# The hand-overs of a two-layer decoder trunk: first half block by block, chunk steps interleaved, late halves taken from PSUM

## The edit

- TensorE runs the first half of the next product's three blocks one block after the other; only the first block takes its chunks as they come. The second half still goes chunk by chunk through the three blocks, but (but for the last hand-over) in the order 5, 6, 7, 0 to 4, and the sums for the pre-norm stand earlier in it.
- VectorE runs the update of the next chunk, the addition of this one and the low part of the one before, in turn; the low parts of the weights (`split_block`) come behind the first half's chunks, the last one behind the second half's.
- At u = 0 and 2 ScalarE squares the last three blocks straight from PSUM, and VectorE reads the late halves from PSUM in `update`; at u = 1 three reads of late halves stand between the chunks (`LATE_AT`).
- GpSimd adds two of the three late squares to the sum (`add_halves`), and `post_total` has one matmul for the third where it had three; it stands one or two chunks earlier.
- The squares of the new residual have other buffers.

The diff, cut:

```diff
+LATE_FIRST = (5, 6, 7, 0, 1, 2, 3, 4)
+LATE_AT = (1, 3, 5)
+
+
+def half_order(u, h):
+    return LATE_FIRST if h and u < 3 else range(DC)
+
+
+def from_psum(u, h, k):
+    return h == 1 and u % 2 == 0 and k < 3
+
+
+def normed_at(u, h, k):
+
+    at = [(v, g, j) for v in range(4) for g in range(2) for j in range(DC)]
+    return sum(not from_psum(*t) for t in at if t <= (u, h, k))
...
+            with ExitStack() as s2:
+                sqx_mix = [sb_in(s2, f"sqx_mix{i}", [P, DC, HALF]) for i in range(2)]
...
-            sqx = [sb_in(s, f"sqx{i}", [P, DC, HALF]) for i in range(2)]
+            sqx_mlp = [sb_in(s, f"sqx_mlp{i}", [P, DC, HALF]) for i in range(2)]
+            sqx = [sqx_mix, sqx_mlp, sqx_mix]
...
+            def add_halves(u):
+
+                pool.wait_ge(sq_added, ADDED * (POST[u] + 1))
+                for h in range(2):
+                    for i in range(2):
+                        pool.wait_ge(half_squared, 6 * u + 3 * h + i + 1)
+                        if i:
+                            pool.wait_ge(half_added, 4 * u + 2 * h + i)
+                        nc.gpsimd.tensor_tensor(ssum[:, part(u, h)], ssum[:, part(u, h)], sqy[:, i, part(u, h)], ALU.add)\
+                            .then_inc(half_added, 1)
...
             def square_last(u, h, i):
 
-                if h == 0:
-                    act.wait_ge(half_read, 6 * u + i + 1)
+                if u % 2:
+                    if h == 0:
+                        act.wait_ge(half_read, 6 * u + i + 1)
+                    else:
+                        act.wait_ge(blk_read, read_at(G_LAST[u] + 5 + i) + 1)
+                    src = y[:, 5 + i, part(u, h)]
                 else:
-                    act.wait_ge(blk_read, read_at(G_LAST[u] + 5 + i) + 1)
-                nc.scalar.activation(sqy[:, i, part(u, h)], y[:, 5 + i, part(u, h)], ACT.Square).then_inc(half_squared, 1)
+                    if h == 0:
+                        act.wait_ge(half_mm, 6 * u + i + 1)
+                    else:
+                        act.wait_ge(blk_mm, read_at(G_LAST[u] + 5 + i) + 1)
+                    src = ps[:, last_bank(u, 5 + i) + h, 0:width(u)]
+                nc.scalar.activation(sqy[:, i, part(u, h)], src, ACT.Square).then_inc(half_squared, 1)
...
             def boundary(u, row):
 
...
                 for i in range(3):
                     square_last(u, 0, i)
                 post_inverse(u, 0)
+                for k in range(2):
+                    round_half(u, 0, k, row)
                 square_last(u, 1, 0)
+                for k in range(2, 4):
+                    round_half(u, 0, k, row)
+                square_last(u, 1, 1)
                 round_block(g)
-                for c in range(2):
-                    round_half(u, 0, c, row)
-                square_last(u, 1, 1)
+                for k in range(4, 6):
+                    round_half(u, 0, k, row)
+                if u % 2 == 0:
+                    square_last(u, 1, 2)
+                round_half(u, 0, 6, row)
+                if u % 2:
+                    square_last(u, 1, 2)
+                round_half(u, 0, 7, row)
+                post_inverse(u, 1)
                 round_block(g + 1)
-                round_half(u, 0, 2, row)
-                square_last(u, 1, 2)
-                for c in range(3, 8):
-                    round_half(u, 0, c, row)
-                post_inverse(u, 1)
+                for k in range(2):
+                    round_half(u, 1, k, row)
                 round_block(g + 2)
-                for c in range(6):
-                    round_half(u, 1, c, row)
+                for k in range(2, 5):
+                    round_half(u, 1, k, row)
                 pre_move(u, 0)
-                for c in range(6, 8):
-                    round_half(u, 1, c, row)
+                for k in range(5, 8):
+                    round_half(u, 1, k, row)
                 pre_inverse(u, 0)
                 pre_move(u, 1)
                 pre_inverse(u, 1)
...
+                    dve.wait_ge(half_squared, 6 * u + 3 * h + i + 1)
                     nc.vector.tensor_copy(dst, src).then_inc(done, 1)
...
+            def update(u, h, k, row):
+
+                c, cols = half_order(u, h)[k], part(u, h)
+                if k == 0:
                     dve.wait_ge(norm_inverse, 4 * u + h + 1)
-                nc.vector.scalar_tensor_tensor(y[:, c, cols], y[:, c, cols], gain[:, row + c:row + c + 1], rstd_post[:, cols],
-                                               ALU.mult, ALU.mult).then_inc(y_normed, 1)
-
-            def add_update(u, h, c):
-
-                cols = part(u, h)
-                dve.wait_ge(y_normed, 16 * u + 8 * h + c + 1)
+                if from_psum(u, h, k):
+                    dve.wait_ge(blk_mm, read_at(G_LAST[u] + c) + 1)
+                    nc.vector.scalar_tensor_tensor(y[:, c, cols], ps[:, last_bank(u, c) + 1, 0:width(u)], gain[:, row + c:row + c + 1],
+                                                   rstd_post[:, cols], ALU.mult, ALU.mult).then_inc(blk_read, 1)
+                else:
+                    nc.vector.scalar_tensor_tensor(y[:, c, cols], y[:, c, cols], gain[:, row + c:row + c + 1], rstd_post[:, cols],
+                                                   ALU.mult, ALU.mult).then_inc(y_normed, 1)
+
+            def add_update(u, h, k):
+
+                c, cols = half_order(u, h)[k], part(u, h)
+                if from_psum(u, h, k):
+                    dve.wait_ge(blk_read, read_at(G_LAST[u] + c) + 1)
+                else:
+                    dve.wait_ge(y_normed, normed_at(u, h, k))
                 nc.vector.tensor_tensor(x[:, c, cols], x[:, c, cols], y[:, c, cols], ALU.add).then_inc(x_updated, 1)
...
-            def next_inputs(u, h, cs, row_out, row_in):
-
-                for c in cs:
-                    update(u, h, c, row_out)
-                    add_update(u, h, c)
-                    if c:
-                        split_half(u, h, c - 1, row_in)
-                    if c == DC - 1:
-                        split_half(u, h, c, row_in)
+            def next_inputs(u, h, row_out, row_in):
+
+                update(u, h, 0, row_out)
+                for k in range(DC):
+                    if k < DC - 1:
+                        update(u, h, k + 1, row_out)
+                    add_update(u, h, k)
+                    if k:
+                        split_half(u, h, k - 1, row_in)
+                    if u % 2 and h == 0 and k in LATE_AT:
+                        last_half(u, 1, LATE_AT.index(k))
+                split_half(u, h, DC - 1, row_in)
 
             def boundary(u, row_out, row_in):
 
                 g = G_LAST[u] + 5 + SPLIT
                 for i in range(3):
                     last_half(u, 0, i)
-                last_half(u, 1, 0)
+                next_inputs(u, 0, row_out, row_in)
                 split_block(g)
-                next_inputs(u, 0, range(0, 2), row_out, row_in)
-                last_half(u, 1, 1)
                 split_block(g + 1)
-                next_inputs(u, 0, range(2, 3), row_out, row_in)
-                last_half(u, 1, 2)
-                next_inputs(u, 0, range(3, 8), row_out, row_in)
+                next_inputs(u, 1, row_out, row_in)
                 split_block(g + 2)
...
+                pe.wait_ge(half_added, 4 * u + 2 * h + 2)
                 pe.wait_ge(half_squared, 6 * u + 3 * h + 3)
                 if u:
                     pe.wait_ge(norm_root, 4 * u - 1 + h)
                 if u == 2:
                     pe.wait_ge(st_ready, GH)
                 nc.tensor.matmul(ps[:, 6 + h, 0:w], ones[:], ssum[:, part(u, h)], start=True, stop=False)
-                for i in range(3):
-                    last = nc.tensor.matmul(ps[:, 6 + h, 0:w], ones[:], sqy[:, i, part(u, h)], start=False, stop=(i == 2))
-                last.then_inc(post_summed, 1)
+                nc.tensor.matmul(ps[:, 6 + h, 0:w], ones[:], sqy[:, 2, part(u, h)], start=False, stop=True).then_inc(post_summed, 1)
...
-                        if i == 0 and c == 4:
+                        if i == 0 and c == 2 + u % 2:
                             post_total(u, 0)
...
             def next_blocks(u):
 
                 g = G_NEXT[u]
+
+                def chunk_product(h, i, c):
+                    return half_chunk(ps[:, next_bank(u, i) + h, 0:width(u)], g + i, c, (act_hi, act_lo), part(u, h), half_order(u, h))
+
+                pe.wait_ge(half_read, 6 * u + 3)
                 for i in range(3):
                     pe.wait_ge(w_split, g + i + 1)
-                for h in range(2):
-                    if h == 0:
-                        pe.wait_ge(half_read, 6 * u + 3)
-                    else:
-                        pe.wait_ge(blk_read, read_at(G_LAST[u] + 7) + 1)
                     for c in range(DC):
-                        if h == 0 and c == 3:
-                            post_total(u, 1)
-                        if h == 1 and c == 6:
-                            pre_total(u, 0)
```

(76 more changed lines are left out.)

## The computation

```python
for i in range(DEPTH):
    ...
    xp = xp + rmsnorm(mp, norm_post_mix[i])
    xp = xp + rmsnorm(sq_relu_mlp(rmsnorm(xp, norm_pre_mlp[i]), mlp_w_up[i], mlp_w_down[i]), norm_post_mlp[i])
    # the sample tokens xs likewise

def rmsnorm(x, w):
    y = x * rsqrt(mean(x * x, axis=-1) + EPS)
    return y * w

def sq_relu_mlp(h, w_up, w_down):
    return square(relu(h @ w_up)) @ w_down
```

## The kernel as it stood

| quantity | value |
|---|---|
| time, median of 3 runs | 1479.57 us (1479.23 to 1480.83) |
| the profiled execution: its time, its span | 1480.23 us, 1478.6 us |
| TensorE matmul busy | 1415.3 us (96%), 11605 matmuls |
| VectorE busy | 694.5 us (47%) |
| ScalarE busy | 495.4 us (34%) |
| GpSimd busy | 307.4 us (21%) |
| share of the chain that ended last | TensorE 89%, VectorE 5%, ScalarE 3% |
| mean granted TensorE clock | 0.985 of full speed |

### One profiled run, no edit

How to read it: one execution, slowest core, us unless ns; L and a number is a source line. 1 busy time by engine, 2 the same in 40 slices (tenths; PEclk the granted TensorE clock), 3 DMA queues, 4 the chain that set the end, 5 groups by cost and what they waited for, 6 DMA issues and landing times.

```text
span 1478.6 us, 28959 instructions
## 1 busy us (share of the span) xinstructions
PE 1415.3 (96%) x11605; PEld 1292.7 (87%) x11605; DVE 694.5 (47%) x1128; ACT 495.4 (34%) x954; POOL 307.4 (21%) x268
## 2 busy tenths in 40 slices
PE   8999997899999999999998999999999999999997
PEld 7656665689899999999997887889989999999996
DVE  5457676434633433434356545545463343343434
ACT  5355562324421212212245333434352122221222
POOL 2210014010420502404310000001042050240530
PEclk9999997899999999999999999999999999999999
DMA  8400022222223222232223333222223323223321
GB/s 244 119 8 1 1 63 74 75 87 58 86 86 86 85 86 84 86 85 84 88 58 89 90 104 112 78 90 74 70 72 90 94 86 88 85 85 86 86 70 61
DMA packets 203905, 120.27 MB, mean 81 GB/s; under 512 B 13990, under 2 KB 199616, under 8 KB 203808
## 3 DMA queue, kind: packets, MB, share of 16 engines
q1 hardware_dynamic: 197776, 104.74, 24.8%
q0 software_dynamic: 6032, 14.17, 3.0%
HBM read 111.30 MB, written 7.59 MB: 80 GB/s over the span
## 4 chain that ended last, share of the span: by engine, by line
PE 89%; DVE 5%; ACT 3%; issue 2%; DMA 1%; SPq 0%; DVEq 0%; ACTq 0%
PE ps L1880 61%; PE ps L1943 8%; PE ps L2100 2%; PE ps L2136 1%; PE ps L2083 1%; PE ps L2259 1%; PE ps L2194 1%; DVE stat L1485 1%; PE ps L2119 1%; PE ps L1904 1%; PE ps L1921 1%; PE ps L2277 1%; ACT w_hi L828 1%; PE ps L2085 1%; PE ps L2431 1%
## 5 line engine op out<-in xcount | busy, mean ns | idle before, releaser
L828 ACT CAST w_hi<-w_raw 128x1024 fp32r<-128x1024 f32 x172 | 180.2, 1049 | 677.6 <-PE ps L1880 647.8
L1880 PE MATMUL ps<-act_hi,w_hi 128*128 128x280 f32 (+1 forms) x1408 | 296.8, 292 | 7.4 <-DVE relu L1628 3.9
L1880 PE MATMUL ps<-act_hi,w_lo 128*128 128x280 f32 (+1 forms) x1408 | 294.9, 291 | 0.0
L1880 PE MATMUL ps<-act_lo,w_hi 128*128 128x280 f32 (+1 forms) x1408 | 293.9, 290 | 0.0
L1302 DVE TENSOR_TENSOR w_lo<-w_raw,w_hi 128x1024 fp32r<-128x1024 f32 x172 | 254.9, 1484 | 75.1 <-ACT w_hi L828 75.0
L1880 PEld LDWEIGHTS ps<-act_hi,w_hi 128*128 128x128 f32 x1408 | 222.6, 188 | 13.9 <-issue 12.7
L1880 PEld LDWEIGHTS ps<-act_hi,w_lo 128*128 128x128 f32 x1408 | 223.7, 189 | 0.0
L1880 PEld LDWEIGHTS ps<-act_lo,w_hi 128*128 128x128 f32 x1408 | 222.5, 189 | 0.0
L1880 PE MATMUL ps<-h_hi,w_lo 128*128 128x280 f32 (+1 forms) x928 | 193.7, 290 | 0.0
L1880 PE MATMUL ps<-h_hi,w_hi 128*128 128x280 f32 (+1 forms) x928 | 192.9, 289 | 0.0
L1880 PE MATMUL ps<-h_lo,w_hi 128*128 128x280 f32 (+1 forms) x928 | 192.8, 289 | 0.0
(11 more groups left out here) (327 smaller groups left out, 1885.0 us busy)
## 6 DMA issues: line engine op xcount, KB each, us to landing
w_raw<-in_mlp_w_up_dram SPq DMA_DIRECT2D x64, 512.0 KB, 4.1
w_raw<-in_mlp_w_down_dram SPq DMA_DIRECT2D x64, 512.0 KB, 3.8
w_raw<-in_gla_w_in_dram SPq DMA_DIRECT2D x24, 512.0 KB, 3.8
pg_ckv<-in_cache_ckv_dram SPq DMA_DIRECT2D x64, 128.0 KB, 2.5
w_raw<-in_mla_w_o_dram SPq DMA_DIRECT2D x8, 512.0 KB, 4.3
sts<-in_state_gla_dram POOLq DMA_DIRECT2D x4, 1024.0 KB, 6.5
out_dram<-sts POOLq DMA_DIRECT2D x4, 1024.0 KB, 5.1
w_raw<-in_gla_w_o_dram SPq DMA_DIRECT2D x8, 512.0 KB, 3.9
```

The lines of the kernel that those rows point to most:

```text
L828: nc.scalar.copy(w_hi[slot(g)][:], w_raw[raw_slot(g)][:]).then_inc(w_rounded, 1)
L1880: last = nc.tensor.matmul(out[:, h, 0:n], w[:, c, :], a[:, c, t0 + n * h:t0 + n * h + n], start=(c == 0 and k == 0), stop=(c == DC - 1 and ...
```

## On the chip

The changed kernel takes 1457.55 us (median of 4 runs, 1455.9 to 1458.6) against 1480.2 us before (1479.23 to 1481.5): 22.65 us less. The profiled execution took 1455.9 us, with a span of 1454.2 us and a mean granted TensorE clock of 0.992.

What follows compares the result with a forecast made beforehand. TensorE was taken to bound the kernel (96% busy). Savings of about 5 us at the first and third hand-overs, 4.5 at the second and 1 at the end sum to 15.5 us, giving 1464.0 us, range 1457 to 1472.

Steps and rivals of the forecast that it cites:

- the sum for the length of a hand-over: First hand-over: VectorE's chain ends near 375.2, TensorE needs about 5.5 us more, so it ends near 380.7 rather than 385.1.
- The main cause: At each hand-over's start: weight splits behind the first half and a shorter sum let VectorE's first update start about 4.8 us earlier.
- The chunk's price: VectorE in the hand-over: each 128x280 chunk costs 0.50 + 0.45 + 0.50 = 1.45 us, sixteen chunks 23.2 us.
- What ends the second half: Hand-over's end: VectorE's chain ends near 375.2, with about 5.5 us of TensorE behind it, against 1.9 before.
- The low clock: First block of each hand-over: TensorE is only trickle-fed, so 1 us is allowed for a low clock.
- The wait for the relu: Hand-over's end: with the total before the last two chunks, about 1.5 us of the 2.0 us wait goes.
- the end of the kernel: After the last product: the shorter sum saves 1 us.
- The rival: First-half product: trickle holds the clock low, 7 us per hand-over, with stalls ending near 1488 us; slower given 0.06.
- The sums and late halves: Hand-over's start: two of the sum's three square matmuls go to GpSimd, 0.95 us, within the 4.8 us earlier first update.

## Afterwards

### Why the prediction was right in direction and too small in size

Forecast were 1464.0 us, 1457 to 1472, that is 15.5 us less; measured were 1457.55 us against 1480.2 us, 22.65 us less. (From the 1479.57 us that the forecast started from, the measured ratio of 0.9841 gives 1456.0 us, just below its range.) The step that failed is the sum for the length of a hand-over: it priced VectorE's chunks too high, took VectorE for the engine that ends the second half, and added 1 us for a low clock that did not come.

- **The main cause holds, as one half of a pair.** The forecast was that VectorE's first update would start 4.8 us earlier, with the weights' low parts behind the chunks and a shorter sum; the trace has it 17.4 us after the start of the late halves (the last three blocks' second token half on TensorE) before the change and 12.2 us after it, 5.2 us earlier. What the forecast did not see is that this is worth nothing without the other new order. With the low parts put back ahead of the chunks the kernel took 1479.1 us, and with TensorE's first half put back to chunk by chunk 1481.4 us, beside 1481.0 us before the change: either one undone loses all, or all but 1.9 us, of the gain. With both undone it took 1470.4 us. So the main cause is the pair, at about 12 of the 22.7 us; the other parts kept 10.6 us without it. Low parts behind the chunks give VectorE its early start, and a first half taken block by block needs only one block's weights to begin, and gives TensorE work while VectorE does the low parts.
- **The chunk's price was mis-sized.** The forecast added three durations, 0.50 + 0.45 + 0.50 = 1.45 us, 23.2 us for sixteen chunks. They overlap: starts lie 1.33 us apart in the old order and 1.21 us with the steps in turn, 19.4 us for sixteen. The end of VectorE's chain was forecast 39.6 us after the late halves' start (375.2 less 335.64) and came at 36.4 us (367.72 less 331.33). Undoing the steps in turn alone cost 3.5 us.
- **What ends the second half was wrong.** The forecast had VectorE's chain set it, with 5.5 us of TensorE behind. In the trace TensorE runs from the second block's start, at 24.4 us, to 42.8 us without a wait for it; VectorE had finished the last chunk's low part 6.4 us earlier. The forecast's end of the hand-over, 45.1 us from its start, was 2.2 us too late for these two reasons: in its own terms (first update, eight chunks, one weight split) the second block would start at 25.5 us, so by this estimate 1.1 us lie ahead of that start and 1.1 us behind it.
- **A reading of the kernel before was off as well,** though the sum did not use it: 383.2 us, called the end of VectorE's chain, is where TensorE starts its last nine matmuls. VectorE's last low part ended at 381.1 us, with 4.0 us of TensorE behind it and not 1.9:

```profile
380.58 0.51 DVE L1343 SCALAR_TENSOR_TENSOR act_lo<-x,gain,act_hi 128x280 fp32r<-128x280 f32 x1 [0.18 <-ACT act_hi L873]
```

- **The low clock was not paid.** An allowance of 1 us at each hand-over, for a clock lowered while TensorE is fed in trickles, was not needed: the granted clock was 1.00 through all three hand-overs, where it had been 0.69 from 360 to 363 us before the change. TensorE still had late halves to do while the first chunks came. The higher clock is itself a part of the gain that the forecast had no term for: by an estimate from the clock's stretches before the change it gives back up to 1.7 us at each hand-over. No run took the clock alone out of the kernel before, so how much of the gain it makes is not shown.
- **The wait for the relu** (TensorE's restart on the next product, which waits until VectorE has read the first finished block) fell less than forecast: from the hand-over's last matmul to the restart it was 1.96 us before (385.12 to 387.08) and 1.05 us after (374.14 to 375.19), 0.9 us less where 1.5 were forecast.
- **Together:** 2.2 us for the end, 1 us for the clock and 0.6 us the other way make the difference between the 5 us forecast for the first hand-over and the 7.6 us measured. The second gave 5.6 us for 4.5, the third 7.5 for 5, the end of the kernel 0.9 for 1; the two later hand-overs were not taken apart in this way.
- **The rival** (a clock held low by the trickle) did not happen in the changed kernel, but with the low parts ahead of the chunks it did: the clock fell to 0.50 while three matmuls came at a time, and stayed there into the second block. With idle matmuls that held it at 1.00 that kernel took 1478.2 us instead of 1479.1, so even there the low clock was a small part of the loss, about 2 us at the first hand-over. The Trainium skill, "TensorE: Matmul & The Clock Gate", section "HAM oscillation — how this bites in real kernels", describes a kernel of thin matmuls that run at half clock after each wait for data, and advises a loop order that keeps the engine fed; these traces agree, with 0.50 in one order and 1.00 in the other.

The sums and late halves, which the forecast counted within the first update's earlier start and 1 us at the end, were worth 7.1 us when they alone were put back (1465.7 us): the first update came 1.7 us later, and three copies stood in VectorE's chain. Left open is the 1.5 us by which the time between the hand-overs grew; all of it lies in the gated attention after the second one, a stage that took 244.8 to 247.4 us in the eight traces, kernels with long and short hand-overs mixed.

### What to carry to other kernels

Where one engine prepares inputs for another, move everything that the first few steps don't need behind them, and change the consumer's order with it so that it can begin with what is there: here neither half paid without the other. Price a run of short instructions by starts in the trace, not by the sum of durations, and put another chunk's step between an instruction and the one that waits for it. Then look for which engine ends each half of the stage: here VectorE paced the first block, and TensorE alone set the end.

### What the runs showed of the hardware

- A VectorE addition that waits for the update just before it started 0.54 us after that update's start (128x280, f32); behind an update of another chunk it started after 0.42 us. The Trainium skill, "VectorE: DVE Perf Modes", section "The DRAIN you can't avoid", says that a semaphore after each of eight copies cost nothing extra. Here a wait for the instruction's own predecessor cost 0.12 us; the measurement decides for this pair.
- Gaps of similar length ended differently: before the change TensorE waited 2.46 us and the granted clock was then 0.74 and 0.69 in two stretches of 3 us; with the low parts ahead of the chunks and the first half chunk by chunk it waited 2.1 us at the first hand-over and the clock stayed at 1.00, while at the second hand-over of that same run, behind a wait of 2.7 us, it was 0.50 from 760 to 763 us. So few gaps do not show what decides it.
- The granted clock ahead of the first hand-over, from 220 to 300 us, where no kernel here edits anything, lay between 0.76 and 1.00 in stretches of 20 us, and the point where the late halves start moved by 4.3 us from trace to trace.
